# Choice of experts: fp32 products made of three fp32r ones, query sums in two PSUM halves, first loads moved into the stage before

### What is the reference?

```python
def peer_ffn(xn, lp):
    x = xn.reshape(-1, D_MODEL)                                     # D_MODEL = 1024
    q = (x @ lp['peer_wq']).reshape(N, PEER_HEADS, 2, PEER_DHALF)   # 8 heads, 2 x 128
    s = jnp.einsum('nhcd,ckd->nhck', q, lp['peer_subkeys'])
    v1, i1 = lax.top_k(s[:, :, 0], PEER_TOPK)                       # 16
    v2, i2 = lax.top_k(s[:, :, 1], PEER_TOPK)
    cand = (v1[..., :, None] + v2[..., None, :]).reshape(N, PEER_HEADS, 256)
    sc, ci = lax.top_k(cand, PEER_TOPK)
    e1 = jnp.take_along_axis(i1, ci // PEER_TOPK, axis=-1)
    e2 = jnp.take_along_axis(i2, ci % PEER_TOPK, axis=-1)
    idx = e1 * N_KEYS + e2
    gate = jax.nn.softmax(sc, axis=-1)
    ...
    hid = jax.nn.gelu(jnp.einsum('td,thkd->thk', xb, u_tab[ib]), approximate=False) * gb
    return jnp.einsum('thk,thkd->td', hid, v_tab[ib])
```

### Which lines change?

Every fp32 operand of the query and hidden products is kept as a high part (rounded to fp32r by ScalarE) and a rest (the difference). The products are high x high, high x rest and rest x high in one sum. Tokens: highs on ScalarE, rests on VectorE, at the start of the stage. Query weights and transposed tables: highs on ScalarE, rests on GpSimd, whose program is unrolled. A query is now summed half by half, each half in its own PSUM bank with its own copy out. The first two weight tiles, the keys and the first two tables are loaded in the closing stage, to the top of SBUF. The blocks are dealt out to the heads anew, 24 as before.

```diff
@@ -1681,7 +1681,7 @@
             nc.vector.tensor_copy(oT[:, :, SEQ:TQ], pN[:, 0:HA * DEC].rearrange("p (h b) -> p h b", h=HA)).then_inc(taken, 1)
 
 
-def merge_branches(nc, ins, c, mix, gates, gscr, xT, mixed):
+def merge_branches(nc, ins, c, mix, gates, gscr, xT, mixed, ahead):
 
 
     H = TQ // 2
@@ -1731,6 +1731,7 @@
                     sp.dma_start(gates[:, rows, :], gscr[:, rows, :]).then_inc(gates_in, 16)
             for n in range(2, NT):
                 load(n)
+            ahead.start(sp)
 
         @blk.tensor
         def _(pe):
@@ -1916,7 +1917,7 @@
 
 
 
-WITH_HEAD = [0, 0, 0, 1, 1, 1, 1, 20]
+WITH_HEAD = [1, 2, 2, 2, 2, 2, 2, 11]
 PICK_BLOCKS = sum(WITH_HEAD)
 SPREAD_BLOCKS, STORE_BLOCKS = 12, 4
 EARLY = PICK_BLOCKS + SPREAD_BLOCKS + STORE_BLOCKS
@@ -1925,7 +1926,37 @@
 TB = 4
 
 
-def peer_choose(nc, ins, c, xn, eT, rows_of, gate_of, hscr):
+class Ahead:
+    def __init__(self, nc, ins, g):
+        at = nc.sbuf_top - 4 * (4 * D + 2 * P)
+        place = lambda name, shape, n: nc.alloc_sbuf_tensor_at(f"ahead_{name}", shape, F32, offset=at + 4 * n)
+        self.w = [place(f"w{b}", [P, KD, P], b * D) for b in range(2)]
+        self.U = [place(f"U{b}", [P, D], (2 + b) * D) for b in range(2)]
+        self.keys = place("keys", [P, 2, P], 4 * D)
+        self.wv = ins["peer_wq"][0].rearrange("(c p) n -> p c n", p=P)
+        self.uv = ins["peer_u"][0].rearrange("(a b) d -> a b d", b=KEYS)
+        self.subkeys = ins["peer_subkeys"][0].rearrange("c k d -> k c d")
+        self.loaded = [g.sem(f"ahead_loaded{e}") for e in range(2)]
+        self.u_in = [g.sem(f"ahead_u_in{e}") for e in range(2)]
+        self.keys_in = g.sem("ahead_keys_in")
+    def weights(self, sp, q):
+        sp.dma_start(self.w[q % 2][:, :, :], self.wv[:, :, q * P:(q + 1) * P]).then_inc(self.loaded[q % 2], 16)
+    def table(self, sp, n):
+        sp.dma_start(self.U[n % 2][:, :], self.uv[:, n, :]).then_inc(self.u_in[n % 2], 16)
+    def start(self, sp):
+        self.weights(sp, 0)
+        sp.dma_start(self.keys[:, :, :], self.subkeys).then_inc(self.keys_in, 16)
+        self.weights(sp, 1)
+        self.table(sp, 0)
+        self.table(sp, 1)
+def peer_choose(nc, c, xn, eT, rows_of, gate_of, hscr, ahead):
 
 
 
@@ -1936,11 +1967,10 @@
     h2 = TQ // 2
     UN = len(UNITS)
     units = lambda h: UN if h < PH else 1
-    wv = ins["peer_wq"][0].rearrange("(c p) n -> p c n", p=P)
-    uv = ins["peer_u"][0].rearrange("(a b) d -> a b d", b=KEYS)
     with Stage(nc, "pick") as s:
-        wt = [s.sb(f"w{b}", [P, KD, P]) for b in range(2)]
-        kr = s.sb("kr", [P, 2, P])
+        wt, kr, U = ahead.w, ahead.keys, ahead.U
+        wh, wl = ([s.sb(f"{m}{b}", [P, KD, P], F32R) for b in range(2)] for m in ("wh", "wl"))
+        xh, xl = (s.sb(m, [P, KD, TQ], F32R) for m in ("xh", "xl"))
         kT = s.sb("kT", [P, 2, P])
         qT = s.sb("qT", [P, 2, TQ])
         S = [s.sb(f"S{g}", [P, UN * 2, KEYS])[0:w] for g in range(2)]
@@ -1963,17 +1993,19 @@
         bestw = s.sb("bestw", [P, 1, TOPK])
         exw = s.sb("exw", [P, 1, 3, TOPK])
         zw = s.sb("zw", [P, 1])
-        U = [s.sb(f"U{b}", [P, D]) for b in range(2)]
         UT = [s.sb(f"UT{b}", [P, KD, P]) for b in range(2)]
+        UH, UL = ([s.sb(f"{m}{b}", [P, KD, P], F32R) for b in range(2)] for m in ("UH", "UL"))
         hid = [s.sb(f"hid{b}", [P, DT]) for b in range(2)]
         acc = s.ps("acc", [P, 2, 512])
         pS = s.ps("pS", [P, 12, KEYS])
         pU = s.ps("pU", [P, 2, 4, P])
         pH = s.ps("pH", [P, 512])
...
@@ -1985,29 +2017,22 @@
 
         @blk.sync
         def _(sp):
-            def weights(h, e):
-                if h:
-                    sp.wait_ge(done[e], h)
-                sp.dma_start(wt[e][:, :, :], wv[:, :, (2 * h + e) * P:(2 * h + e + 1) * P]).then_inc(loaded[e], 16)
+            def weights(q):
+                sp.wait_ge(wlow, q - 1)
+                ahead.weights(sp, q)
 
             def table(n):
-                if n >= 2:
-                    sp.wait_ge(u_turned, 2 * (n - 1))
-                sp.dma_start(U[n % 2][:, :], uv[:, n, :]).then_inc(u_in[n % 2], 16)
+                sp.wait_ge(u_turned, 2 * (n - 1))
+                ahead.table(sp, n)
 
             def keep(n):
                 sp.wait_ge(cleared, n + 1)
                 sp.dma_start(hscr[:, n, :], hid[n % 2][:, :]).then_inc(kept[n % 2], 16)
 
-            weights(0, 0)
-            sp.dma_start(kr[:, :, :], ins["peer_subkeys"][0].rearrange("c k d -> k c d")).then_inc(keys, 16)
-            weights(0, 1)
-            table(0)
-            table(1)
             for h in range(PH):
                 if h + 1 < PH:
-                    weights(h + 1, 0)
-                    weights(h + 1, 1)
+                    weights(2 * h + 2)
+                    weights(2 * h + 3)
                 for n in blocks(h):
                     if n + 2 < PICK_BLOCKS:
                         table(n + 2)
@@ -2028,25 +2053,31 @@
 
             def hidden_of(n):
 
-                pe.wait_ge(cut, 2 * n + 2)
+                pe.wait_ge(u_rest, n + 1)
                 if n:
                     pe.wait_ge(cleared, n)
                 for k in range(KD):
-                    last = nc.tensor.matmul(pH[:, 0:DT], UT[n % 2][:, k, :], xn[:, k, 0:DT], start=(k == 0), stop=(k == KD - 1))
+                    for i, (u, x) in enumerate(((UH, xh), (UH, xl), (UL, xh))):
+                        last = nc.tensor.matmul(pH[:, 0:DT], u[n % 2][:, k, :], x[:, k, 0:DT],
+                                                start=(k == 0 and i == 0), stop=(k == KD - 1 and i == 2))
                 last.then_inc(hidden, 1)
 
             def query(h, e):
-                pe.wait_ge(loaded[e], 16 * (h + 1))
-                if h or e:
-                    pe.wait_ge(queried, 2 * h + e)
-                for k in range(KD):
-                    for a in range(2):
-                        last = nc.tensor.matmul(acc[:, a, 0:h2], wt[e][:, k, :], xn[:, k, a * h2:a * h2 + h2],
-                                                start=(k == 0), stop=(k == KD - 1))
-                last.then_inc(done[e], 1)
+                q = 2 * h + e
+                pe.wait_ge(wlow, q + 1)
+                for a in range(2):
+                    if q:
+                        pe.wait_ge(queried, 2 * (q - 1) + a + 1)
+                    for k in range(KD):
+                        if q == 0 and a == 0:
+                            pe.wait_ge(xlow, k + 1)
+                        for i, (l, x) in enumerate(((wh, xh), (wh, xl), (wl, xh))):
+                            last = nc.tensor.matmul(acc[:, a, 0:h2], l[q % 2][:, k, :], x[:, k, a * h2:a * h2 + h2],
+                                                    start=(k == 0 and i == 0), stop=(k == KD - 1 and i == 2))
+                    last.then_inc(done, 1)
 
             def score(h):
-                pe.wait_ge(queried, 2 * h + 2)
+                pe.wait_ge(queried, 4 * h + 4)
                 pe.wait_ge(copied, h + 1)
                 for e in range(2):
                     for j, (t0, n) in enumerate(UNITS):
@@ -2092,7 +2123,8 @@
                     act.wait_ge(u_turned, 2 * n + a + 1)
                     if n >= 2:
                         act.wait_ge(hidden, n - 1)
-                    sc(nc)(UT[n % 2][:, 4 * a:4 * a + 4, :], pU[:, a, :, :], ACT.Copy).then_inc(cut, 1)
+                    sc(nc)(UT[n % 2][:, 4 * a:4 * a + 4, :], pU[:, a, :, :], ACT.Copy)
+                    sc(nc)(UH[n % 2][:, 4 * a:4 * a + 4, :], pU[:, a, :, :], ACT.Copy).then_inc(cut, 1)
 
             def clear(n):
                 act.wait_ge(hidden, n + 1)
@@ -2100,12 +2132,23 @@
                     act.wait_ge(kept[n % 2], 16 * (n // 2))
                 sc(nc)(hid[n % 2][:, :], pH[:, 0:DT], ACT.Copy).then_inc(cleared, 1)
 
+            def split(q):
+                act.wait_ge(loaded[q % 2], 16 * (q // 2 + 1))
+                if q >= 2:
+                    act.wait_ge(done, 2 * (q - 2) + 2)
+                sc(nc)(wh[q % 2][:, :, :], wt[q % 2][:, :, :], ACT.Copy).then_inc(whigh, 1)
             def query(h, e):
-                act.wait_ge(done[e], h + 1)
-                if h:
-                    act.wait_ge(scored, h)
-                sc(nc)(q16[:, e, h, :], acc[:, 1, h2 - WIDE:h2], ACT.Copy)
-                sc(nc)(halves3(qT[:, e:e + 1, :]), acc[:, :, 0:h2], ACT.Copy).then_inc(queried, 1)
+                q = 2 * h + e
+                for a in range(2):
+                    act.wait_ge(done, 2 * q + a + 1)
+                    if h:
+                        act.wait_ge(scored, h)
+                    if a:
+                        sc(nc)(q16[:, e, h, :], acc[:, 1, h2 - WIDE:h2], ACT.Copy)
+                    sc(nc)(qT[:, e, a * h2:a * h2 + h2], acc[:, a, 0:h2], ACT.Copy).then_inc(queried, 1)
+                if q + 2 < 2 * PH:
+                    split(q + 2)
 
             def score(h):
                 act.wait_ge(scored, h + 1)
@@ -2116,6 +2159,10 @@
```

(58 more changed lines are left out.)

### Where does the old version spend its time?

How to read it: one execution, slowest core, us unless ns; L and a number is a source line. 1 busy time by engine, 2 the same in 40 slices (tenths; PEclk the granted TensorE clock), 3 DMA queues, 4 the chain that set the end, 5 groups by cost and what they waited for, 6 DMA issues and landing times. The chain is left out here.

```text
span 2487.3 us, 44282 instructions
## 1 busy us (share of the span) xinstructions
PE 2253.2 (91%) x16758; PEld 1996.8 (80%) x16758; DVE 1647.8 (66%) x3387; ACT 782.3 (31%) x1390; POOL 836.6 (34%) x686
## 2 busy tenths in 40 slices
PE   2999898898699887999899969999999899999998
PEld 1999897775534786776588769999999899999997
DVE  2672474545683634997099637877777688888885
ACT  1422232213322210112277533333333233333321
POOL 2000000000121000323000046677777667777762
PEclk9999899888788898999999979999999999999999
DMA  2223001212284312213229977887888678888871
GB/s 73 69 78 124 32 5 37 75 53 86 84 288 144 123 41 79 71 61 120 88 79 232 234 280 283 306 340 288 304 301 309 248 264 302 331 339 306 330 283 35
DMA packets 256772, 442.91 MB, mean 178 GB/s; under 512 B 81552, under 2 KB 182347, under 8 KB 241900
## 3 DMA queue, kind: packets, MB, share of 16 engines
q1 hardware_dynamic: 206444, 261.58, 32.6%
q0 software_dynamic: 50176, 179.28, 19.0%
HBM read 398.50 MB, written 42.30 MB: 177 GB/s over the span
## 5 line engine op out<-in xcount | busy, mean ns | idle before, releaser
L2691 POOL TENSOR_TENSOR experts_VL<-experts_V,experts_VH 128x2048 fp32r<-128x2048 f32 x64 | 297.5, 4648 | 226.5 <-ACT experts_VH L2617 226.2
L2568 PE MATMUL experts_pV<-experts_GH,experts_VH 128*128 128x376 f32 x1024 | 360.4, 352 | 9.5 <-DVE keep_xT L2736 8.6
L2568 PE MATMUL experts_pV<-experts_GH,experts_VL 128*128 128x376 f32 x1024 | 344.0, 336 | 0.0
L2568 PE MATMUL experts_pV<-experts_GL,experts_VH 128*128 128x376 f32 x1024 | 342.9, 335 | 0.0
L2736 DVE TENSOR_TENSOR keep_xT<-experts_pV,keep_xT 128x376 f32<-128x376 f32 x512 | 273.0, 543 | 71.0 <-PE experts_pV L2568 70.8
L2555 PE MATMUL experts_pH<-keep_xl,experts_UH 128*128 128x376 f32 x704 | 236.6, 336 | 0.0
L2555 PE MATMUL experts_pH<-keep_xh,experts_UL 128*128 128x376 f32 x704 | 236.5, 336 | 0.0
L2555 PE MATMUL experts_pH<-keep_xh,experts_UH 128*128 128x376 f32 x704 | 236.2, 335 | 0.0
L2568 PEld LDWEIGHTS experts_pV<-experts_GH,experts_VH 128*128 128x128 f32 x1024 | 195.1, 191 | 15.4 <-DVE keep_xT L2736 15.2
L2611 ACT ACTIVATE experts_UH<-experts_pU 128x512 fp32r<-128x512 f32 x176 | 105.3, 598 | 324.4 <-PE experts_pU L2543 324.4
L2568 PEld LDWEIGHTS experts_pV<-experts_GL,experts_VH 128*128 128x128 f32 x1024 | 195.2, 191 | 0.0
(11 more groups left out here) (470 smaller groups left out, 5186.6 us busy)
## 6 DMA issues: line engine op xcount, KB each, us to landing
experts_V<-in_peer_v SPq DMA_DIRECT2D x64, 1024.0 KB, 6.3
experts_U<-in_peer_u SPq DMA_DIRECT2D x44, 1024.0 KB, 8.8
experts_M<-scratch_gates SPq DMA_DIRECT2D x64, 344.0 KB, 3.0
keep_K<-in_cache_k SPq DMA_DIRECT2D x64, 256.0 KB, 3.5
keep_V<-in_cache_v POOLq DMA_DIRECT2D x64, 256.0 KB, 3.8
front_w<-in_w_in SPq DMA_DIRECT2D x30, 512.0 KB, 3.9
scratch_gates<-spread_M SPq DMA_DIRECT2D x2, 7680.0 KB, 36.7
pick_U<-in_peer_u SPq DMA_DIRECT2D x24, 512.0 KB, 3.7
```

The lines of the kernel that those rows point to most:

```text
L2568: last = nc.tensor.matmul(bank(q, n)[:, 0:DT], l, r, start=(t == 0), stop=(t == 5))
L2691: nc.gpsimd.tensor_tensor(VL[q.b][:, :, :], V[q.b][:, :, :], VH[q.b][:, :, :].bitcast(F32), ALU.subtract).then_inc(v_lo, 1)
```

### How long did it take before?

| | |
|---|---|
| time, median of 3 executions | 2484.28 us (2482.46 to 2486.17) |
| profiled execution, span | 2487.3 us |
| TensorE products, busy over the span | 2253.2 us, 91% |
| VectorE, busy over the span | 1647.8 us, 66% |
| GpSimd, busy over the span | 836.6 us, 34% |
| choosing stage, first query product to the last hidden values | 941.7 to 1232.9 us |

### What was expected?

TensorE was taken to be full in the stage that chooses the experts, with VectorE done 61 us early. The terms -51 + 60 + 29 = +38 us gave 2523 us, range 2500 to 2546.

### What happened to the run time?

The edit cost 1.8% of the run time.

The changed kernel took 2531.1 us (median of 4, 2523.0 to 2536.8) against 2485.2 us in the executions beside it: 1.018 of the time before, 95% interval 1.0154 to 1.0207, about 45 us slower. The profiled execution is the quickest of the four (span 2521.7 us, against 2487.3); what made the other three longer was not traced.

The account below looks back on a forecast made before the run.

Parts of the forecast that it names:

- The gain on TensorE: Expert-choosing stage: shorter fp32r products save 24 us over 16 queries and 27 us over 24 blocks, 51 us in all.
- The early fetch: Start of the choosing stage: counted at nothing, since the first split now stands where the DMA wait stood.
- The stalls in the heads: Heads 2 to 6: TensorE stands still about 10 us in each while GpSimd's queued work delays blocks, 50 us.
- the first heads and a lower clock: Choosing stage: 10 us more for the first heads and for a lower clock behind TensorE's gaps, a guess.
- The end of the stage: Last blocks: GpSimd takes eleven rests before pairs and look; VectorE's 34 us chain starts late, adding 29 us.
- the split work costs more than it saves: Rival in the follow-up forecasts, choosing stage: time stays above 2485 us whatever GpSimd's order; no chance given.
- the new dealing out of blocks costs the time by itself: Rival in the follow-up forecasts: later queries, scores and selection make it alone 20 to 40 us slower; no chance given.
- The way in which the kernel could have been faster: Choosing stage: GpSimd's work stays hidden behind TensorE and VectorE, stage 40 us shorter, 2444 us; faster given 0.08.

### Why was the prediction right?

**The main cause** is the order of GpSimd's program. The change gave GpSimd the rests of weights and tables that the split products need, one subtraction each, and put them into one queue with the two operations that the selection needs (pairs and look). In the heads behind the first and ahead of the last, the rests of the tables stood behind the selection's work, and at the end the selection's work stood behind the rests. TensorE's waits for table rests came to 52.9 us, and its wait for the selection at the end grew from 4.5 to 28.3 us. With only that order altered in both places, the same instructions took 2466.8 us instead of 2531.1, 0.9926 of the kernel before (0.9901 to 0.9951) instead of 1.018. The Trainium skill, "PSUM — Partial Sum Buffer", section "Engine vs sequencer instructions", says that the queues of ScalarE, VectorE and GpSimd are strictly first in, first out. The trace agrees: a table rest whose inputs had been cut by 1065.6 us ran only after a weight rest, pairs and two products of the look, from 1081.05 to 1089.90 without a pause.

**The gain on TensorE.** The forecast was 51 us from shorter products: a query of 5.7 us instead of 7.2, a block of 4.1 instead of 5.2. The new paces held, 5.8 and 4.1. The old ones were read too high: 7.2 and 5.2 us are busy times of whole groups, with the end of the last product in them, while the new ones are counted from start to start. Counted so, the old ones are 7.0 and 5.06 us, and 16 queries and 24 blocks give 16 x 1.2 + 24 x 0.95 = 42 us. The three-product form is a gain on this engine, but 9 us less than forecast. The early fetch had been counted at nothing, and that held: at the start TensorE waited 15.8 us for the tokens' rests, where it had waited 15.7 for a DMA.

**The stalls in the heads.** The forecast was 50 us of standing still in heads 2 to 6, and 10 us for the first heads and a lower clock, called a guess. The trace shows 52.9 us of waits of the hidden products for table rests: 9.3 us in each of heads 2 to 6 and 6.5 in the first two. The lower clock is seen too: from the first query to the last scores 0.87 of the full clock was granted, where the same part had 0.99 before. By the starts in the trace, 10 to 19 products behind each of the six longest waits ran at about half the pace (0.31 us instead of 0.17), some 13 us in all. So what was guessed at 10 us was nearer 20. The Trainium skill, "TensorE: Matmul & The Clock Gate", section "What's actually happening", gives TensorE two clocks, 1.2 and 2.4 GHz, chosen by how busy it has been. The trace agrees: 0.50 was granted over the end of one such gap (1086 to 1095 us) and 1.00 soon behind it. With the table rests moved ahead of pairs and look in every head but the last, the waits fell to 22.2 us and the time to 2484.8 us, ratio 0.9995. This is the larger of the two losses.

**The end of the stage.** The forecast was that the selection's last part, done 61 us early before, would begin behind the last eleven rests and lengthen the stage by 29 us. From the last hidden values to the end it took 32.0 us instead of 8.3, 23.7 more: the mechanism held, and the term was 5 us too large: VectorE could go on behind the first half of the look, 4.4 us after the last rest (1241.89 to 1246.31) instead of 7.5, and ScalarE's load of its exponential table, 1.28 us, which had come behind the last copy of hidden values, was done while the selection still ran. With pairs and looks put between the last rests, the wait of TensorE for the selection fell from 28.3 to 4.5 us, and the time to 2509.0 us, ratio 1.010. That is less than the term, because the looks then held up the rests behind them, and the last blocks ended 10.9 us later.

**The sum.** +38 us was forecast and about +45 measured (1.018 of 2485). The parts of the stage as the trace shows them are -42 for the products, +53 for the waits for table rests, +13 for the lower clock and +24 at the end; TensorE's other waits were 6 us shorter, for which there was no term. That makes about +42, and the stage grew by 41.8 us. Each loss came where and how it had been forecast. That the number came so near is in part luck: the gain was 9 us smaller and the lower clock with the first heads 10 us dearer than forecast, and against these 19 us stand 15 that went the other way, 5 at the end, 4 in heads 2 to 6 and the 6 of the other waits. Outside the stage the traced execution was 7 us shorter than before, which had no term either, and no run shows why.

**The rivals.** That the split work costs more than it saves is out: all of it is still in the kernel that took 2466.8 us. That the new dealing out of blocks costs the time by itself is out: in fp32, with nothing else changed, it took 2484.7 us, ratio 0.999. It did take VectorE's lead at the end from 61.4 to 14.7 us, and the split products with the old dealing out were not run. The way in which the kernel could have been faster, GpSimd's work hidden and 2444 us, was partly reached by reordering. 27.9 us of waits for rests are left there, for the most part because in each head a weight rest and a table rest still follow ScalarE's split of the second weight one behind the other (2.8 us of waiting in most heads). Whether they can be hidden as well, by a third weight buffer or by giving some rests to another engine, was not tried.

Left open: the executions of the changed kernel lay 14 us apart, and only the quickest was traced; why the others were longer isn't known.

### What carries over to other kernels?

When work is added to an engine that looks idle, read its program in order and ask of each instruction what it waits for and who waits for it: a subtraction of 2.4 us cost TensorE up to 9.3 us, because it stood behind work that could not start yet or was not needed yet. Put what the bounding engine needs next at the front of the shared queue and what has slack behind it; and in a last stretch without a next head, interleave, so that neither consumer waits for all of the other's work. A redistribution that is free by itself can still use up slack: here it took VectorE's lead at the end from 61.4 to 14.7 us. Whether the old lead would have hidden part of the loss was not run.

### What did the runs show of the hardware?

A gap can cost twice: behind a gap of 9.28 us TensorE ran its first ten or so products at 0.31 us instead of 0.17, while behind a gap of 2.79 us in the reordered kernel the pace was 0.17 us from the second product on. The short gaps were not all free: behind another of 2.80 us in the same kernel eight products started 0.31 us apart.

```profile
984.01 0.68 PE L2061 MATMUL pick_pH<-pick_xh,pick_UH 128*128 128x376 f32 x1 [2.80 <-POOL pick_UL L2196]
984.49 0.52 PE L2061 MATMUL pick_pH<-pick_xl,pick_UH 128*128 128x376 f32 x1
984.80 0.52 PE L2061 MATMUL pick_pH<-pick_xh,pick_UL 128*128 128x376 f32 x1
```

Over the heads the granted clock was 0.87 with the long gaps and 0.97 with the short ones, as this window of the reordered kernel shows:

```profile
936.00:1133.00 197.00, 170.57 (x1230) 166.62 (x1231) 146.20 (x659) 69.43 (x137) 104.71 (x45) 0.97 0.28 86
```
